# The rest of every fourth weight unit made by an accumulating DMA instead of by VectorE

### Which function is being tuned?

```python
proj = rmsnorm(x) @ w_in                     # (256, 2048) @ (2048, 18432)
rq, rk, rv, rz, dq, dk, dv, dz, g_ret, g_diff = split(proj)
o_ret = rmsnorm(retention(rotary(rq), rotary(rk), rv)) * silu(rz)
o_diff = rmsnorm(diff_attention(rotary(dq), rotary(dk), dv)) * 0.8 * silu(dz)
mixed = sigmoid(g_ret) * (o_ret @ w_ret_up) + sigmoid(g_diff) * (o_diff @ w_diff_up)
out = rmsnorm(x + mixed @ w_out)
```

### Which lines change?

For units n = 43, 47, 51, ..., 375 (84 units) VectorE's subtraction is left out. ScalarE writes the rounded part with the opposite sign into `w_lo` after it has written `w_hi`, and a DMA issued by GpSimd adds `raw` onto `w_lo`. TensorE's unit, and the next load into that slot of `raw`, wait for that DMA. GpSimd issues the DMAs at fixed places of its program. VectorE still waits for the rounding and passes its semaphore on.

```diff
--- before.py
+++ after.py
@@ -83,6 +83,7 @@
 TURN = 16 * STRIPS
 WARM_UPS = 8
 TURN_LAG = AHEAD + RING + 1
+ADDED_FROM, ADDED_STEP = 43, 4
 
 
 def first_order():
@@ -106,6 +107,16 @@
 def unit_at(n):
 
     return ORDER[n] if n < len(ORDER) else (n // UNITS, n % UNITS)
+
+
+def is_added(n):
+
+    return n >= ADDED_FROM and n < U_END - UNITS and (n - ADDED_FROM) % ADDED_STEP == 0
+
+
+def added_before(n):
+
+    return sum(is_added(i) for i in range(n))
 
 
 def weight_groups():
@@ -247,6 +258,8 @@
         half_hi_ready = sem("half_hi_ready")
         raw_landed = [sem(f"raw_landed{s}") for s in range(RING)]
         hi_ready = sem("hi_ready")
+        minus_hi_ready = sem("minus_hi_ready")
+        rest_added = sem("rest_added")
         units_split = sem("units_split")
         units_done = sem("units_done")
         filled = [sem(f"filled{b}") for b in range(8)]
@@ -384,6 +397,8 @@
                 s = n % RING
 
                 sp.wait_ge(units_split, 2 * (n + 1))
+                if is_added(n - RING):
+                    sp.wait_ge(rest_added, 16 * (added_before(n - RING) + 1))
                 if n == 0:
                     sp.dma_start(xt_raw[:, 0, :], x_t[:, 0, :]).then_inc(first_x_landed, 16)
                     sp.dma_start(raw[:, s, 0, :], w[:, 0, col:col + COLS]).then_inc(half_landed[0], 16)
@@ -510,6 +525,17 @@
                     pool.tensor_scalar(rope_sb[:, kinds, b, :], rope_sb[:, kinds, b, :], x_rstd[:, b:b + 1], 1.0,
                                        ALU.mult, ALU.mult).then_inc(rope_ready, 1)
 
+            added = [n for n in range(U_END) if is_added(n)]
+            state = {"next": 0}
+
+            def add_rests(until):
+
+                while state["next"] < len(added) and added[state["next"]] < until:
+                    n = added[state["next"]]
+                    pool.wait_ge(minus_hi_ready, state["next"] + 1)
+                    pool.dma_start(w_lo[:, n % RING, :, :], raw[:, n % RING, :, :], accum_op=ALU.add).then_inc(rest_added, 16)
+                    state["next"] += 1
+
             def head_rstd(count, m, eps):
 
                 pool.wait_ge(squares_done, count + 1)
@@ -521,8 +547,10 @@
 
             for it in range(RET_ITS):
                 for m in range(4):
+                    add_rests(it * RET_G * UNITS + 45 + 8 * (m // 2) + FIRST - 5)
                     head_rstd(it * 4 + m, m, eps_sb[:, 0:2])
             for it in range(DIFF_ITS):
+                add_rests(U_DIFF + it * DIFF_G * UNITS + 28)
                 pool.wait_ge(sub_ready, 1)
                 for b in range(BLOCKS):
 
@@ -530,8 +558,10 @@
                     z = zs[:, b, 0:COLS].rearrange("p (a e) -> p a e", a=2)
                     pool.tensor_tensor(z, z, sub08[:, :].unsqueeze(1).broadcast_to([P, 2, V]), ALU.mult) \
                         .then_inc(z_weighted, 1)
+                add_rests(U_DIFF + it * DIFF_G * UNITS + 36)
                 for a in range(2):
                     head_rstd(it * 2 + (HEADS + a), a, eps_sb[:, 2:4])
+            add_rests(U_END)
 
             pool.wait_ge(x_again, 32)
             for j in range(GROUPS_D - 1):
@@ -560,6 +590,8 @@
                 act.wait_ge(units_done, n + 1)
                 act.wait_ge(raw_landed[s], (n - s) * 4 + 16)
                 act.activation(w_hi[:, s, :, :], raw[:, s, :, :], ACT.Copy).then_inc(hi_ready, 1)
+                if is_added(n):
+                    act.activation(w_lo[:, s, :, :], raw[:, s, :, :], ACT.Copy, scale=-1.0).then_inc(minus_hi_ready, 1)
 
             def group_done(n_last):
 
@@ -802,6 +834,11 @@
             def split_lo(n, u):
 
                 s = u % RING
+                if is_added(n):
+                    dve.wait_ge(hi_ready, n + 1)
+                    dve.wait_ge(units_split, 2 * (n + RING))
+                    dve.sem_inc(units_split, 2)
+                    return
                 dve.wait_ge(hi_ready, n + 1)
                 dve.tensor_tensor(w_lo[:, s, :, :], raw[:, s, :, :], w_hi[:, s, :, :].bitcast(F32), ALU.subtract) \
                    .then_inc(units_split, 2)
@@ -1215,6 +1252,8 @@
                         pe.wait_ge(xt_lo_ready, KU * u + kk + 1)
                     if kk == 0:
                         pe.wait_ge(units_split, 2 * n + (2 * RING + 2))
+                    if kk == 0 and is_added(n):
+                        pe.wait_ge(rest_added, 16 * (added_before(n) + 1))
                     for b in range(BLOCKS):
                         mm = three_passes(n % RING, u, kk, banks + b, b, left_hi, left_lo)
                 mm.then_inc(units_done, 1)
```

### What does the profiler show before the change?

One profiled execution on the slowest core, in us unless ns is written; L12 is line 12 of the kernel. 1 busy time (PEld: TensorE's weight loads), 2 busy tenths in 40 slices (PEclk: granted clock), 3 DMA queues, 4 the chain that ended last, 5 costly groups with the idle time before them and its releaser, 6 DMA issues.

```text
span 1090.7 us, 13141 instructions
## 1 busy us (share of the span) xinstructions
PE 1080.9 (99%) x4888; PEld 899.3 (82%) x4888; DVE 686.6 (63%) x848; ACT 528.6 (48%) x689; POOL 47.1 (4%) x63
## 2 busy tenths in 40 slices
PE   9999999999999999999999999999999999999997
PEld 7888888888888888888888888888888888888885
DVE  6685575485566455567766767576757676676554
ACT  6554455344455433344654464446544554444443
POOL 0100000000000000000100002000200020000111
PEclk9999999999999999999999999999999999999999
DMA  9877667666667555667576766766677666666862
GB/s 324 304 247 219 182 196 209 193 195 212 193 175 226 192 194 193 193 179 242 170 216 185 220 199 197 211 202 196 205 209 212 195 206 203 211 207 210 320 214 102
DMA packets 141072, 227.97 MB, mean 209 GB/s; under 512 B 14416, under 2 KB 40784, under 8 KB 140240
## 3 DMA queue, kind: packets, MB, share of 16 engines
q1 hardware_dynamic: 140448, 223.98, 66.6%
q10 hardware_dynamic: 560, 3.15, 0.7%
HBM read 210.84 MB, written 2.10 MB: 195 GB/s over the span
## 4 chain that ended last, share of the span: by engine, by line
PE 98%; issue 1%; DMA 1%; SPq 0%; DVE 0%; ACT 0%; ACTq 0%; POOLq 0%; POOL 0%; DVEq 0%
PE bank L1228 31%; PE bank L1226 31%; PE bank L1227 31%; PE bank L1236 1%; PE bank L1235 1%; PE bank L1234 1%; DMA raw<-w_in_dram 1%; PE bank L1313 0%; PE bank L1198 0%; PE bank L1250 0%; PE bank L1249 0%; PE bank L1248 0%; PE bank L1205 0%; PE bank L1202 0%; PE bank L1270 0%
## 5 line engine op out<-in xcount | busy, mean ns | idle before, releaser
L806 DVE TENSOR_TENSOR w_lo<-raw,w_hi 128x1024 fp32r<-128x1024 f32 x380 | 471.1, 1245 | 370.8 <-ACT w_hi L562 369.9
L562 ACT ACTIVATE w_hi<-raw 128x1024 fp32r<-128x1024 f32 x380 | 403.0, 1061 | 520.5 <-PE bank L1228 489.4
L1226 PE MATMUL bank<-w_hi,xt_hi 128*128 128x512 f32 x1264 | 493.1, 390 | 0.0
L1228 PE MATMUL bank<-w_hi,xt_lo 128*128 128x512 f32 x1264 | 491.9, 389 | 0.0
L1227 PE MATMUL bank<-w_lo,xt_hi 128*128 128x512 f32 x1264 | 491.8, 389 | 0.0
L1228 PEld LDWEIGHTS bank<-w_hi,xt_lo 128*128 128x128 f32 x1264 | 237.2, 188 | 49.4
L1227 PEld LDWEIGHTS bank<-w_lo,xt_hi 128*128 128x128 f32 x1264 | 237.3, 188 | 48.8
L1226 PEld LDWEIGHTS bank<-w_hi,xt_hi 128*128 128x128 f32 x1264 | 237.3, 188 | 48.7
L1226 PE MATMUL bank<-w_hi,ot_hi 128*128 128x512 f32 x256 | 99.6, 389 | 0.0
L1227 PE MATMUL bank<-w_lo,ot_hi 128*128 128x512 f32 x256 | 99.6, 389 | 0.0
L1228 PE MATMUL bank<-w_hi,ot_lo 128*128 128x512 f32 x256 | 99.6, 389 | 0.0
(11 more groups left out here) (112 smaller groups left out, 473.4 us busy)
## 6 DMA issues: line engine op xcount, KB each, us to landing
raw<-w_in_dram SPq DMA_DIRECT2D x284, 512.0 KB, 4.2
raw<-w_ret_up_dram SPq DMA_DIRECT2D x32, 512.0 KB, 4.1
raw<-w_diff_up_dram SPq DMA_DIRECT2D x32, 512.0 KB, 4.3
raw<-w_out_dram SPq DMA_DIRECT2D x32, 512.0 KB, 4.4
rot<-squares_t SPq DMA_DIRECT2D x96, 64.0 KB, 2.4
zs<-squares_t SPq DMA_DIRECT2D x48, 64.0 KB, 2.2
normed<-squares_t SPq DMA_DIRECT2D x48, 64.0 KB, 2.2
raw<-w_in_dram SPq DMA_DIRECT2D x8, 256.0 KB, 5.9
```

The source lines that it names most:

```text
L562: act.activation(w_hi[:, s, :, :], raw[:, s, :, :], ACT.Copy).then_inc(hi_ready, 1)
L806: dve.tensor_tensor(w_lo[:, s, :, :], raw[:, s, :, :], w_hi[:, s, :, :].bitcast(F32), ALU.subtract) \
L1226: pe.matmul(bank[bk][:, :], hi, w_hi[:, s, kk, :], start=k == 0, stop=False)
L1228: return pe.matmul(bank[bk][:, :], lo, w_hi[:, s, kk, :], start=False, stop=k == KT - 1)
```

### How fast was the old version?

| | |
|---|---|
| time, median of 2 runs | 1092.64 us (1092.31 to 1092.97) |
| span of the profiled execution, first to last record | 1090.7 us |
| TensorE matmul busy | 1080.9 us, 99% |
| VectorE busy | 686.6 us, 63% |
| ScalarE busy | 528.6 us, 48% |
| GpSimd busy | 47.1 us, 4% |
| DMA | 227.97 MB, mean 209 GB/s |
| granted TensorE clock | tenths of 9 or more in all 40 slices |

### What did the forecast say?

TensorE, busy 99% of the span, was taken to bound the kernel. 83 slot turns add 130 to 215 us, other TensorE work takes back some tens, GpSimd may delay a few transfers: 1240 us, range 1145 to 1380.

### Did it help?

The kernel now needs 13.1% more time.

The changed kernel takes 1235.90 us (median of 2 runs, 1233.32 to 1238.48) against 1092.64 us: a ratio of 1.1314, 95% interval 1.1256 to 1.1371. It is slower by 143 us. The profiled execution has a time of 1238.48 us and a span of 1236.7 us.

A forecast was written before the change was run, and what follows sets the result against it.

The forecast's parts named there:

- nothing can be gained: VectorE's subtraction, dropped for 84 of 384 units: not on the chain, as ScalarE's rounding waits for TensorE; gain nothing.
- a load's landing time: Start of the transfer estimate: a 512 KB load, 4.2 us from issue to landing, moving as many bytes as the transfer.
- one more share of the engines: Added to the transfer for its second operand: about 1.7 us; with something for GpSimd, the transfer makes 6 to 7 us.
- one loop: Ring slot 3: load 4.2 us, two ScalarE passes 2.1, accumulating transfer, semaphores; hidden only with a transfer under 4.4 us.
- a turn of it: Slot loop: 12.5 to 13.5 us, 1.6 to 2.6 over TensorE's four units; 83 turns add 130 to 215 us.
- other work: TensorE's work between the units: takes back some tens of us from what the turns add.
- some tenths: Semaphores in one turn of the slot's loop: some tenths of a us, an estimate.
- GpSimd's place in its program: GpSimd stands in order behind its waits for head work: may delay a few transfers by some microseconds each.
- strongest way to the other side: Transfer as long as a plain load, 4.2 us: loop just closes behind TensorE, near 1095 us; chance within 2% 0.09.

### Why was the prediction right, and where a step of it was not?

The main cause of the 143 us: TensorE, which was busy 99% of the time, now stands still until the accumulating transfers land, as the transfer is too long for the time that the ring of four slots leaves it. With the transfer replaced by a bare semaphore, and everything else of the change kept but eight issues of GpSimd moved ahead, the kernel took 1092.11 us, as before (1092.08). With those issues moved ahead and the transfer in place it took 1208.2 us. So 116 us are the transfers, and 28 us, from 1235.9 to 1208.2 us, are GpSimd's order. A plain copy of the same bytes in the transfer's place (1132.8 us) brought back 75 of the 116 us, so that much is the addition's; half of the bytes with the addition (1134.3 us) brought back 74.

- The prediction said that nothing can be gained, as VectorE's subtraction is not on the chain. Right: with 84 subtractions less and no transfer the time was the same to 0.1%.
- It said that the time would be about 1240 us, between 1145 and 1380. Measured 1235.9 us. The number is nearer than the steps that led to it, and that is in part luck: what it took too long in the transfer is about what it left out elsewhere.
- It took the transfer for 6 to 7 us, from a load's landing time plus one more share of the engines. It takes 4.5 us at least and 4.6 in the median; beside two loads it takes 6 to 9.5, and the mean is 5.4. The share that the addition puts on top was foreseen as about 1.7 us of all 16 engines and is 1.4 (2.80 against 1.44 for a plain copy). What was too high was the start, the load's 4.2 us: a plain copy issued by GpSimd took 3.2 in the median.
- It put the cost down to one loop, in which the next load of the slot waits for the transfer, and made a turn of it 12.5 to 13.5 us, against 10.9 us of TensorE for four units. The turn is 13.0 us in the mean (83 turns between the roundings at 117.5 and at 1197.0 us; 11.2 us in the kernel before, as TensorE has other work too, which the prediction foresaw). It is made up of other terms: passes 2.0 us, hand-over 0.75 instead of some tenths, transfer 5.4 instead of 6 to 7, load 4.2, and 0.6 until ScalarE begins. The loop is there: 49 of 83 roundings began within 0.2 us of the landing of their load.
- That this loop is all that holds the kernel is the step that failed. With the next load freed from the transfer the kernel took 1250.0 us, no less. There is a second bound, which the prediction left out, TensorE's own: it needs the rest 8.2 us after the rounding began, of which the passes and the hand-over take 2.3, so a transfer over 5.9 us stops it directly. Freed loads ran beside the transfers, which then took 6.3 us in the median instead of 4.6, and this bound took over.
- It said nothing of the clock. 44 of the 146 us by which the span grew are matmuls that took longer, and the granted clock is lower after such stalls: 5.5 us without a matmul were followed by 4.1 us at 0.53. The stalls of TensorE cost more than their own length.
- It said that GpSimd's place in its program may delay a few transfers by some microseconds each. Right: eight were issued 2.7 or 7.3 us after ScalarE's pass had ended instead of 0.3, and with these moved ahead 28 us came back.
- Its strongest way to the other side was a transfer as short as a plain load, 4.2 us, with the time near 1095 us. A transfer shorter still in the median, the plain copy's 3.2 us, gave 1132.8 us, so that side was less near than the prediction said. Its median is short, but its longest took 7.6 us, and 26 of 83 roundings still began within 0.2 us of the landing of their load: what counts are the late turns, which TensorE, busy 99% before, has little time to make up.

What stays open: how the last 41 us with the plain copy come about. In its trace the span is 43.5 us longer than before: 30.3 us more idle time of TensorE, of which 22.7 end at a landing of the copy, and 13.2 us of longer matmuls. Loads of w_in took 4.7 us in the median there against 3.9 with no transfer. No run separated copies that come late from loads that are held or slowed by them.

### What carries over to other kernels?

That an engine is busy (VectorE for 63% here) is no reason to take work from it: ask first whether the bounding engine ever waits for it. When an operation of 1.2 us in a ring is replaced by one with a DMA's time to landing, count every bound that the ring sets on it (the consumer's next use, and the slot's refill), and count with the late cases beside other transfers, not with the median. Freeing one bound can tighten the other. An accumulating DMA took the engines for about twice the time of a plain one of the same bytes (2.80 against 1.44 us of all 16). Beside weight loads that take 56% of the engines' time it was longer itself (5.4 us in the mean, 4.5 at least), and so were the loads (4.9 us in the median, 3.9 with no transfer).

### What did the runs show of the hardware that was not expected?

- An accumulating transfer of 512 KB within SBUF, issued by GpSimd, landed after 4.5 us at least (4.6 in the median), a plain one after 2.9 (3.2), an accumulating one of 256 KB after 3.2 (3.5).
- GpSimd's issue itself took 0.87 us with the addition, whether 512 or 256 KB, and 0.54 us without it. Costliest groups of the page, with half the bytes:

```profile
L536 POOL DMA_DIRECT2D w_lo<-raw x84 | 73.0, 869 | 873.9 <-ACT w_lo L594 862.1
```

and, with the plain copy,

```profile
L536 POOL DMA_DIRECT2D w_lo<-raw x84 | 45.4, 541 | 892.6 <-ACT w_lo L594 892.6
```

- The kernel's spread grew with the transfers: 1091.84 to 1092.47 us in 10 runs with none, 1199.35 to 1214.68 us in 4 runs with 84.
